# Running sums of two depthwise convolutions moved from SBUF to PSUM in a two-block transformer kernel

## The edit

Running sums of the VectorE taps go to PSUM banks 2 and 5 (tile 1 starts in bank 2 and goes on in bank 5 from tap 12; tile 3 is in bank 5); the last tap writes `ACC`. The short convolution sums in the bank that its projection came in, and the bank is released after Silu. The GLU's second half is scaled in its bank and multiplied out of it. The two products of one scan step (`ws`, `kv`) lie in two halves of one bank. ScalarE's scaled taps for GpSimd use `CA` from the start instead of changing over from `KQ`. The Silu of tile 4 moves ahead of the beats of the first GLU on ScalarE.

```diff
-        ONB = ((4, 5), (6, 7))
+        ONB = ((4, 3), (6, 7))
+        TAP_BANKS, TAP_HOP = (2, 5), 12
+        CVB = (0, 1, 2, 3, 5, 0, 0, 1, 0, 1, 0, 1)
+        def tap_sum(c, q):
+            return ACC[:, c, :] if q == 30 else PS[TAP_BANKS[0] if c == 1 and q < TAP_HOP else TAP_BANKS[1]][:]
...
# TensorE: releases of banks
-                rel[i] = [(cv, (i, 0))]
+                rel[i] = [(cva, conv_tile(i))]
...
                     if n < 7:
-                        b = bank(B_)
                         for h in range(2):
-                            t = one(b[:, h * 128:h * 128 + 128], hd(R4[p], h)[R, tb * 128:tb * 128 + 128],
+                            t = one(b[:, 256 + h * 128:384 + h * 128], hd(R4[p], h)[R, tb * 128:tb * 128 + 128],
                                     VN[R, h, tb, :], True, True)
                         t.then_inc(*gmm((p, "kv", n)))
-                        rel[B_] = [(gdv, (p, "s", n))]
+                        rel[A_] = [(gdv, (p, "s", n))]
...
-                rel[b] = [(glv, (c, "cp"))]
+                rel[b] = [(glv, (c, "glu"))]
...
+            rel[TAP_BANKS[0]] = [(tpd, (1, TAP_HOP))]
             for n in range(6, 12):
                 slab(4 + n, X, "x", beats=3, at_bank=[n % 2])
-                rel[n % 2] = [(cv, (n, 0))]
+                rel[n % 2] = [(cva, conv_tile(n))]
...
+            rel[TAP_BANKS[1]] = [(tpd, (3, 30))]
...
# ScalarE
-                e.activation(dst, CA[n % 2][:], ACT.Silu).then_inc(*cva(tile))
+                e.activation(dst, PS[CVB[n]][:], ACT.Silu).then_inc(*cva(tile))
...
-            tmps = [KQ[:, 2, :], KQ[:, 3, :]]
+            tmps = [CA[0][:], CA[1][:]]
...
             def glu(c, j):
+                if c == 0:
+                    conv_act(4)
                 beat(2 if c == 2 else 3)
                 ahead(j + 5)
                 if c == 0:
-                    conv_act(4)
                     conv_act(5)
...
# VectorE
-                C = CA[n % 2]
+                C = PS[bk]
...
-                if n >= 2:
-                    q, i2 = (n - 2) // 6, (n - 2) % 6
-                    ve.wait_ge(*cva[(i2 // 2) * 4 + 2 * q + i2 % 2])
...
-                        e.tensor_scalar(ACC[:, c, :], src, w, prm("cb", c), ALU.mult, ALU.add).then_inc(*tpd((c, q)))
+                        if c == 3:
+                            ve.wait_ge(*tpd[(1, 30)])
+                        e.tensor_scalar(tap_sum(c, q), src, w, prm("cb", c), ALU.mult, ALU.add).then_inc(*tpd((c, q)))
                     else:
                         ve.wait_ge(*tpd[(c, q - 1)])
-                        e.scalar_tensor_tensor(ACC[:, c, :], src, w, ACC[:, c, :], ALU.mult, ALU.add).then_inc(
+                        if c == 1 and q == TAP_HOP:
+                            ve.wait_ge(*gac[(0, "w", 1)])
+                        e.scalar_tensor_tensor(tap_sum(c, q), src, w, tap_sum(c, q - 1), ALU.mult, ALU.add).then_inc(
                             *tpd((c, q)))
...
                 cp = CP[:, c, 32:32 + T]
+                b = PS[GLB[c][1]][:]
                 ve.wait_ge(*used[j + 1])
+                e.tensor_tensor(b, b, RB[:], ALU.mult).then_inc(*glv((c, "cp")))
+                ve.wait_ge(*glv[(c, "cp")])
+                ve.wait_ge(*gla[c])
                 if c == 3:
                     ve.wait_ge(*mems[7])
-                e.tensor_tensor(cp, PS[GLB[c][1]][:], RB[:], ALU.mult).then_inc(*glv((c, "cp")))
-                ve.wait_ge(*glv[(c, "cp")])
-                ve.wait_ge(*gla[c])
-                e.tensor_tensor(cp, cp, VF[:], ALU.mult).then_inc(*glv((c, "glu")))
+                e.tensor_tensor(cp, b, VF[:], ALU.mult).then_inc(*glv((c, "glu")))
...
-                    if n >= 4:
-                        ve.wait_ge(*tpp[gpb["switch"]])
```

More of the change, by code:

```diff
@@ L396, in program, with conv_tile @@
         gpb = {}
-        ONB = ((4, 5), (6, 7))
+        ONB = ((4, 3), (6, 7))
+        TAP_BANKS, TAP_HOP = (2, 5), 12
+        CVB = (0, 1, 2, 3, 5, 0, 0, 1, 0, 1, 0, 1)
+        def conv_tile(n):
+            p, i = n // 6, n % 6
+            return (i // 2) * 4 + 2 * p + i % 2
+        def tap_sum(c, q):
+            return ACC[:, c, :] if q == 30 else PS[TAP_BANKS[0] if c == 1 and q < TAP_HOP else TAP_BANKS[1]][:]
         RS = (DG[:], PAD[:, 0:T])
@@ L810, in tensor_program @@
             slab(4, X, "x", at_bank=[5])
-            rel[5] = [(cv, (4, 0))]
+            rel[5] = [(cva, conv_tile(4))]
             side.drain()
@@ L814, in tensor_program @@
             slab(5, X, "x", beats=3, at_bank=[0])
-            rel[0] = [(cv, (5, 0))]
+            rel[0] = [(cva, conv_tile(5))]
             bg.add(chain(0))
@@ L1409, in taps_gp @@
                             ac.wait_ge(*tpp[(ON_GP[0], 28 + j)])
-                        if "switch" in gpb:
-                            ac.wait_ge(*cva[11])
-                        gpb[("tmp", c, j)], gpb["last"] = tmps[j % 2], (c, j)
+                        gpb[("tmp", c, j)] = tmps[j % 2]
                         e.activation(tmps[j % 2], src, ACT.Copy, scale=w).then_inc(*tpa((c, j)))
                     yield
-            gpb.pop("switch", 0)
             ahead(7)
@@ L1459, in scalar_program @@
                 conv_act(n)
-            gpb["switch"] = gpb["last"]
-            tmps[:] = [CA[0][:], CA[1][:]]
             glu(2, 16)
@@ L2101, in chain @@
                             t = e.scalar_tensor_tensor(SS[:, h, :], SS[:, h, :], EG[p][:, h, n:n + 1],
-                                                       B_[:, h * 128:h * 128 + 128], ALU.mult, ALU.add)
+                                                       A_[:, 256 + h * 128:384 + h * 128], ALU.mult, ALU.add)
                             if h:
```

## The program it belongs to

```python
def hybrid_mixer(h, w_in, gdn_conv_w, ...):
    z = h @ w_in
    qkv, gate, a_logit, b_logit, cfm_in = jnp.split(z, [s1, s2, s3, s4], axis=-1)
    qkv = jax.nn.silu(causal_dwconv(qkv, gdn_conv_w))          # 4 taps, 12 tiles of 128 channels
    ...
    o = gated_delta_rule_chunked(q, k, v, g, beta)             # per chunk of 64 tokens:
        # v_new = u_i - w_i @ S
        # o     = q_i exp(g) @ S + a_i @ v_new
        # S     = S * exp(g_last) + k_dec^T @ v_new
    ...
    c = jax.nn.glu(cfm_in, axis=-1)
    c = causal_dwconv(c, cfm_dw_w) + cfm_dw_b                  # 31 taps, 4 tiles of 128 channels
    c = jax.nn.silu(layernorm(c, cfm_ln_g, cfm_ln_b))
    return jnp.concatenate([o_gdn, c], axis=-1) @ w_out
```

## Baseline

| | before |
|---|---|
| median of 3 runs | 1735.52 us (1732.88 to 1736.49) |
| span of the profiled execution | 1732.8 us |
| TensorE busy (matmuls) | 1696.6 us (98%) |
| VectorE busy | 1080.3 us (62%) |
| ScalarE busy | 721.2 us (42%) |
| GpSimd busy | 197.4 us (11%) |

### Profiler output for the unedited kernel

One profiled execution on the slowest core, in us unless ns is written; L12 is line 12 of the kernel. 1 busy time (PEld: TensorE's weight loads), 2 busy tenths in 40 slices (PEclk: granted clock), 3 DMA queues, 4 the chain that ended last, 5 costly groups with the idle time before them and its releaser, 6 DMA issues.

```text
span 1732.8 us, 23411 instructions
## 1 busy us (share of the span) xinstructions
PE 1696.6 (98%) x9537; PEld 1420.7 (82%) x9537; DVE 1080.3 (62%) x1570; ACT 721.2 (42%) x1096; POOL 197.4 (11%) x165
## 2 busy tenths in 40 slices
PE   9999998999999999999999999999999999999997
PEld 6776887797798888888898888888898888888886
DVE  6899788764368828738676652556565544454445
ACT  5543345663363223213443233223265645253462
POOL 0365554030020000000100000000010000000001
PEclk9999999999999999999999999999999999999999
DMA  5111122432122322332423223222122222222221
GB/s 201 62 38 49 50 74 84 126 132 62 58 77 86 109 98 92 103 97 86 128 85 104 77 70 104 85 80 97 52 98 73 73 74 85 73 85 74 85 74 49
DMA packets 45147, 147.70 MB, mean 85 GB/s; under 512 B 4977, under 2 KB 8945, under 8 KB 45041
## 3 DMA queue, kind: packets, MB, share of 16 engines
q1 hardware_dynamic: 45040, 146.21, 25.7%
HBM read 144.09 MB, written 2.10 MB: 84 GB/s over the span
## 4 chain that ended last, share of the span: by engine, by line
PE 84%; DVE 12%; issue 2%; ACT 1%; DMA 0%; POOL 0%; SPq 0%; DVEq 0%; ACTq 0%
PE ps L478 21%; PE ps L480 21%; PE ps L479 21%; PE ps L483 20%; DVE sl L1933 2%; DVE acc L2136 2%; DVE ca L1990 1%; DVE y L2342 1%; DVE xl L2359 1%; DVE h L2352 0%; PE ps L1090 0%; DVE ss L2101 0%; DVE ca L1984 0%; DMA raw<-in_wqkv 0%; ACT sh L1251 0%
## 5 line engine op out<-in xcount | busy, mean ns | idle before, releaser
L1251 ACT ACTIVATE sh<-raw 128x1024 fp32r<-128x1024 f32 x260 | 271.0, 1053 | 392.5 <-PE ps L480 270.5
L1933 DVE TENSOR_TENSOR sl<-raw,sh 128x1024 fp32r<-128x1024 f32 x260 | 328.7, 1272 | 125.9 <-ACT sh L1251 125.8
L478 PE MATMUL ps<-xh,sh 128*128 128x512 f32 (+1 forms) x664 | 265.8, 400 | 0.0
L479 PE MATMUL ps<-xh,sl 128*128 128x512 f32 (+1 forms) x664 | 255.0, 384 | 0.0
L480 PE MATMUL ps<-xl,sh 128*128 128x512 f32 (+1 forms) x664 | 255.0, 384 | 0.0
L478 PE MATMUL ps<-sh,xh 128*128 128x512 f32 x384 | 152.5, 397 | 0.0
L479 PE MATMUL ps<-sh,xl 128*128 128x512 f32 x384 | 149.7, 390 | 0.0
L480 PE MATMUL ps<-sl,xh 128*128 128x512 f32 x384 | 149.6, 390 | 0.0
L478 PEld LDWEIGHTS ps<-xh,sh 128*128 128x128 f32 x664 | 125.8, 189 | 26.2 <-issue 1.8
L480 PEld LDWEIGHTS ps<-xl,sh 128*128 128x128 f32 x664 | 125.5, 189 | 25.3
L479 PEld LDWEIGHTS ps<-xh,sl 128*128 128x128 f32 x664 | 125.8, 189 | 23.1 <-issue 1.2
(11 more groups left out here) (413 smaller groups left out, 3383.2 us busy)
## 6 DMA issues: line engine op xcount, KB each, us to landing
raw<-in_wup SPq DMA_DIRECT2D x44, 512.0 KB, 3.5
raw<-in_wdn SPq DMA_DIRECT2D x24, 512.0 KB, 3.4
raw<-in_rqk SPq DMA_DIRECT2D x16, 512.0 KB, 3.9
raw<-in_rv SPq DMA_DIRECT2D x16, 512.0 KB, 3.4
raw<-in_rg SPq DMA_DIRECT2D x16, 512.0 KB, 4.3
raw<-in_rout SPq DMA_DIRECT2D x16, 512.0 KB, 3.4
raw<-in_sv SPq DMA_DIRECT2D x16, 512.0 KB, 3.4
raw<-in_sg SPq DMA_DIRECT2D x16, 512.0 KB, 3.5
```

The source lines that it names most:

```text
L478: e.matmul(dst, wh, ah, start=start, stop=False, skip_group_check=True)
L479: e.matmul(dst, wl, ah, start=False, stop=False, skip_group_check=True)
L1251: e.activation(SH[j % NSPL][:], RAW[j % NRAW][:], ACT.Copy).then_inc(*hi(j))
L1933: e.tensor_tensor(SL[j % NSPL][:], RAW[j % NRAW][:], SH[j % NSPL][:].bitcast(F32), ALU.subtract).then_inc(*lo(j))
```

## Timing with the edit

Faster: a run takes 1.2% less time than it did.

The changed kernel takes 1713.68 us (median of 4 runs, 1711.37 to 1714.39) against 1736.01 us for the kernel before in the same comparison. The ratio is 0.9876, with a 95% interval of 0.9863 to 0.9888: 22.3 us or 1.2% less. The profiled execution spans 1709.5 us (1732.8 before).

The account below looks back on a forecast made before the run. The prediction took TensorE to bound the whole kernel, with VectorE busy 218.4 of 250 us where the change acts. Closing 9 us of gaps less 1 us of cost gave 8 us less: 1727.5 us, between 1719 and 1736.

Parts of the forecast that it names:

- VectorE is held up by interference in SBUF, and that is what opens TensorE's gaps: Mixer, 50 to 300 us: GpSimd's additions slow VectorE's SBUF operations; TensorE, idle 17.8 us, waits longest for VectorE state updates.
- the forecast 31 us: VectorE time removed in all: 21.9 us from the taps, 6.8 us from the convolutions, 2.3 us from the GLU.
- An operation with its sum in PSUM costs 690 ns: Taps (1055 ns), short convolution steps (878 ns) and the GLU's last product (1264 ns) would each cost about 690 ns.
- About half of TensorE's gaps, 9 us, would close: Of TensorE's 17.8 us idle from 50 to 300 us, about 9 us would close with 31 us less on VectorE.
- A little clock: TensorE's granted clock, 0.97 on average from 50 to 300 us, would win a little; no size given.
- The late release of the banks costs 1 us: Releasing projections' banks after Silu, and the GLU's bank later, costs perhaps 1 us, since slabs two apart share a bank.
- the way to a slower kernel: About ten slabs each wait 1 us for the Silu of two tiles before: 1741 us; slower by over 0.2% had chance 0.10.
- The shared bank of the scan products adds no wait: Scan step: the two products sharing one bank add no wait, since each already needs the other's reader.
- Each state update stands behind taps: VectorE's queue in the mixer: taps precede each state update, for which TensorE waits 7.5 us in four waits.

## Looking back

### Why the prediction was wrong

The main cause of the gain is this: a VectorE operation that works in SBUF alone, above all one with two inputs there, is held up when GpSimd works in SBUF at the same time, and in the mixer TensorE waited for what stood behind such operations in VectorE's queue. Shown by the kernel before with nothing but GpSimd's 60 tap additions cut to 8 of their 512 columns: it took 1713.35 us, the changed kernel 1713.68, the kernel before 1736.01. That GpSimd itself was late is not the reason: TensorE had no wait for it, and ScalarE waits for its additions as long in the changed kernel (13.0 us from 50 to 300 us) as in the kernel before (13.2). The changed kernel comes to the same time mainly by keeping the running sums of taps and convolutions out of SBUF: with both put back it took 1729.2 us (against 1733.16 for the kernel before in the same comparison), so the rest of the change is worth 3 to 6 us.

The Trainium skill (SBUF — State Buffer, "Who interferes with whom") states that a VectorE instruction with two SBUF inputs contends with a GpSimd instruction that reads SBUF, and one with at most one SBUF input, outside the two-port modes, does not. The traces agree: in the kernel before, a tap with both inputs in SBUF took from 735 to 1771 ns; in the changed kernel, with its sum in PSUM, from 739 to 758 ns with GpSimd nearly as busy as before (120.3 us against 126.9 from 50 to 300 us).

The prediction added up 9 us for TensorE's gaps, nothing for its clock and 1 us of cost, 8 us in all. The mechanism was right and both terms of the gain were too small: the gaps gave 14.4 us and the clock up to 8.9 us. The clock is the step that took the time out of the range: with the right 14.4 us for the gaps and nothing else changed, the sum is 1735.5 - 14.4 + 1 = 1722.1 us, still inside 1719 to 1736; with 8.9 us for the clock added to the forecast 9 us it is 1718.6 us, outside. Point by point:

- **VectorE is held up by interference in SBUF, and that is what opens TensorE's gaps**: right. But that its total loss of 1080.3 - 1050.7 = 29.6 us is near the forecast 31 us is luck. The 31 us were for taps, convolution steps and the GLU's last product, and these gave 25.1 us (100.0 to 74.9). Most of the remainder is the splits of weights, which the change does not touch and which lost 3.6 us as well (328.7 to 325.1 us).
- **An operation with its sum in PSUM costs 690 ns**: too low by 60 ns for taps and steps, which took 749 and 754 ns; right for the GLU's product, 691 ns. The price was taken from a multiplication of two tensors (683 ns). A multiply-add takes 752 ns when nothing disturbs it, in SBUF or PSUM. The first step of each convolution even became dearer, from a mean of 638 ns (485 at the least) to 754.
- **About half of TensorE's gaps, 9 us, would close**: too low. It was a guess at a share, not a reading. 14.4 of the 17.8 us closed. With GpSimd's additions cut in the changed kernel too, VectorE had 10 us less to do and the kernel took 1712.34 us, so there was nothing left that shortening these operations could close.
- **"A little clock", without a term in the sum**: this is the step that failed most. TensorE's busy time for the same matmuls fell by 8.9 us (225.5 to 216.7 us), more than a third of the gain, at a granted clock of 0.96 before and 1.00 after up to the same point of the program. After a wait of 4.08 us TensorE ran at half clock, with matmuls 0.42 us apart instead of 0.23. One dip of the kernel before, from 235 to 240 us, came with TensorE busy throughout and is worth some 1.7 us of it (an estimate: 0.33 of 5 us); that part is not shown to be the work of the change. The 0.97 for the mixer was among the rows: 3% of 250 us is 7.5 us, and that product was not formed.
- **The late release of the banks costs 1 us**: not seen. TensorE has no wait for a Silu in the changed kernel, so the way to a slower kernel, ten waits of 1 us for a Silu, did not open. (Its terms on 1735.5 us make 1745.5 and not the 1741 us that the prediction gives.) The release was not tried by itself: with the convolutions back in SBUF and their banks released early, the kernel took 1719.06 us, 5.4 us longer.
- **The shared bank of the scan products adds no wait**: no wait for it shows in the changed kernel.
- **Each state update stands behind taps**: not the whole of it. Ahead of the longest wait, 4.08 us, stood two convolution steps, which took 3.45 us, and a split. So busy time is a poor measure of the gain: with the taps alone back in SBUF the kernel took 8.8 us more (1722.52) for 16.7 us of tap time, and with the convolutions alone back 5.4 us more for 2.4 us of VectorE time.

### What to carry to other kernels

When VectorE and GpSimd work side by side, look at the minimum, median and maximum of one VectorE line, not only at its mean. A fast median with a long tail can be interference; here an operand moved to PSUM removed it without making the operation itself faster. To price it, cut the other engine's operations to a few columns with all signals kept: here that one run, 1713.35 us, came to what the whole rearrangement won. When gaps of TensorE are to close, add to the idle time what the granted clock lost in the stretch, and ask which instructions stand just before the one that TensorE waits for, rather than guessing what share of the gaps will close.

### What the runs showed of the hardware

- PSUM operands were neither faster nor slower for the multiply-add of 512 float32 elements: median 752 ns with all operands in SBUF, 749 ns with the sum read from and written to PSUM.
- The multiplication by a scalar lost its fast case: 485 ns at the least from SBUF to SBUF, 754 ns into PSUM (753 to 756 over all twelve). The Trainium skill (VectorE: DVE Perf Modes, "Why PSUM operands drop a tier") says that any PSUM operand holds float32 to the plain rate; the trace agrees.
- A multiplication by a scalar with one tensor input in SBUF was held up too: 485 to 1219 ns from SBUF to SBUF beside GpSimd's full additions, 485 to 489 ns with these cut to 8 columns.
- The interference goes both ways, but GpSimd gained little: its 60 tap additions took 57.4 + 32.9 = 90.3 us before and 85.2 us in the changed kernel; with VectorE's taps alone back in SBUF they took 90.9 us.
- The granted clock fell to 0.67 over 5 us of the kernel before and to 0.66 over 5 us of the changed kernel with GpSimd's additions cut, both times with TensorE busy in all of the 5 us and in the 5 us ahead.
